# A mixed softmax and linear-attention trunk: softmax-head steps re-dealt over the state chain, and one output sum moved behind the mean squares

### What does this kernel compute?

```python
def _rwkv7_step(state, inp):
    r_t, w_t, k_t, v_t, kk_t, a_t = inp
    sa = jnp.einsum('bhvk,bhk->bhv', state, -kk_t)
    state = (state * w_t[:, :, None, :] + sa[..., None] * (kk_t * a_t)[:, :, None, :]
             + v_t[..., None] * k_t[:, :, None, :])
    return state, jnp.einsum('bhvk,bhk->bhv', state, r_t)
...
        mix = jnp.concatenate([rms_norm(o_nsa, norm_nsa_out[l]), rms_norm(o_moba, norm_moba_out[l]), o_rwkv], axis=-1)
        x = x + g1 * (mix @ w_out[l])
```

### What was edited?

Three things change. The order of the steps in the four chunks becomes u0 S7 g0 T6 u1 O5 g1 T7 u2 V12 g2 V13 u3 O7, where V is the value product of a single head, so that V12 and V13 together are the former O6; `values` takes one head and is called twice for an O. VectorE makes the second of the two sums (yu1) after the mean squares and the normalising of the softmax outputs rather than before them. In the last layer one unread product is made in place of two.

```diff
--- before.py
+++ after.py
@@ -112,18 +112,8 @@
         p += 1
     order += [("w1", 0), ("S", p), ("T", p - 1), ("tw", 0), ("O", p - 2)]
     p += 1
-    for c in range(NCH):
-        order += [("u", c)]
-        if c == 0:
-            order += [("S", p), ("T", p - 1)]
-        elif c == 1:
-            order += [("T", p), ("O", p - 1)]
-        elif c == 2:
-            order += [("O", p)]
-        if c < NCH - 1:
-            order += [("g", c)]
-            if c == 0:
-                order += [("O", p - 2)]
+    order += [("u", 0), ("S", p), ("g", 0), ("T", p - 1), ("u", 1), ("O", p - 2), ("g", 1), ("T", p), ("u", 2)]
+    order += [("V", 2 * p - 2), ("g", 2), ("V", 2 * p - 1), ("u", 3), ("O", p)]
     assert p == PAIRED - 1
     order = [(k, n) for k, n in order if k not in "STO" or n >= 0]
     if l < DEPTH - 1:
@@ -149,6 +139,8 @@
         return [("ub0", "a"), ("ub1", "a"), ("ta0", "a"), ("ta1", "a")]
     if kind == "u":
         return [(f"u{n}{b}", "v") for b in range(2)]
+    if kind == "V":
+        return [(f"O{n}", "v")]
     if kind == "g":
         return [(f"g{n}s", "v")]
     return [(f"{kind}{2 * n + h}", "a" if kind == "T" else "v") for h in range(2)]
@@ -1008,18 +1000,16 @@
                         pe.wait_ge(s_ex, l * 16 + 2 * p + h + 1)
                         transposes(l, f"T{2 * p + h}", [(n * P, S_of[p % 2][:, h, n * P:(n + 1) * P]) for n in range(3)])
 
-                def values(p):
-
-                    for h in range(2):
-                        u = 2 * p + h
-                        _, _, _, v, _ = head_of(u)
-                        b = fill(l, f"O{u}")
-                        emptied(l, f"T{u}")
-                        hold()
-                        PTs = PT_of[p % 2][:, h]
-                        mm(b[:, 0:HD], PTs[:, 0:P], v(0), start=True, stop=True)
-                        mm(b[:, HD:2 * HD], PTs[:, P:2 * P], v(0), start=True, stop=False)
-                        done(f"O{u}", mm(b[:, HD:2 * HD], PTs[:, 2 * P:3 * P], v(1), start=False, stop=True))
+                def values(u):
+
+                    _, _, _, v, _ = head_of(u)
+                    b = fill(l, f"O{u}")
+                    emptied(l, f"T{u}")
+                    hold()
+                    PTs = PT_of[u // 2 % 2][:, u % 2]
+                    mm(b[:, 0:HD], PTs[:, 0:P], v(0), start=True, stop=True)
+                    mm(b[:, HD:2 * HD], PTs[:, P:2 * P], v(0), start=True, stop=False)
+                    done(f"O{u}", mm(b[:, HD:2 * HD], PTs[:, 2 * P:3 * P], v(1), start=False, stop=True))
 
                 emptied(l, "qk4")
                 for kind, n in mixed_steps(l):
@@ -1032,6 +1022,8 @@
                     elif kind == "T":
                         scores_T(n)
                     elif kind == "O":
+                        values(2 * n), values(2 * n + 1)
+                    elif kind == "V":
                         values(n)
                     elif kind == "x":
                         pe.wait_ge(s_mask, l * len(LEVELS) + n + 1)
@@ -1118,7 +1110,7 @@
                     done(f"yu{c2}", last)
                 next_rows(2)
                 if l == DEPTH - 1:
-                    unread("mT0", 2)
+                    unread("mT0", 1)
                 pe.wait_ge(s_o, l + 1)
                 srcs = [lambda t, i=i: onsa[:, t, i * P:(i + 1) * P] for i in range(3)] \
                     + [lambda t, i=i: omob[:, t, i * P:(i + 1) * P] for i in range(2)]
@@ -2079,8 +2071,8 @@
                                                              scale=-SCALE, scalar=3e38, op0=ALU.add, op1=ALU.min,
                                                              accum_out=amx[:, t, j:j + 1])
                             free(ins)
-                    elif kind == "O":
-                        for u in (2 * n, 2 * n + 1):
+                    elif kind in "OV":
+                        for u in (2 * n, 2 * n + 1) if kind == "O" else (n,):
                             branch, h = head_of(u)[4]
                             b = take(f"O{u}")
                             d(v.reciprocal(awt[:, u, :], asm[:, u, :]))
@@ -2127,10 +2119,13 @@
                 drained(dve, l, "O15")
                 dve.sem_inc(s_on, 1)
                 drained(dve, l, "ys1")
-                for c2 in range(2):
+                def y_sum(c2):
+
                     b = take(f"yu{c2}")
                     y4 = yT.rearrange("p i (t c s) -> p c t i s", t=TB, c=2)[:, c2]
                     free(tt(y4, b[:, 0:RW].rearrange("p (t i s) -> p t i s", t=TB, i=3), y4, ALU.add))
+
+                y_sum(0)
                 mean_square(1, 2, [(2, 4, NSA_W), (4, 6, MOBA_W)])
                 for t in range(TB):
                     d(ts(onsa[:, t], onsa[:, t], stat[:, 2 + t:3 + t], None, ALU.mult))
@@ -2139,6 +2134,7 @@
                     if t == 0:
                         d(ins)
                 ins.then_inc(s_o, 1)
+                y_sum(1)
 
                 drained(dve, l, "yu1")
                 yf, sf, rf_ = (z.rearrange("p i t -> p (i t)") for z in (yT, ysq, big[:, 5]))
```

### Where does the old version spend its time?

The page is one execution under the profiler, slowest core; times in us unless marked ns, Lnnn a source line. Parts: engine busy times, 40 slices in busy tenths (PEclk is TensorE's granted clock), DMA queues, the critical chain, the costliest instruction groups (busy, mean ns, idle before and its releaser), DMA issues. The chain is left out here.

```text
span 915.8 us, 15899 instructions
## 1 busy us (share of the span) xinstructions
PE 834.3 (91%) x5983; PEld 623.3 (68%) x5983; DVE 648.9 (71%) x1280; ACT 383.9 (42%) x686; POOL 66.2 (7%) x75
## 2 busy tenths in 40 slices
PE   3899799989989789999989999999989879999994
PEld 0587565579864467778767876568885466787873
DVE  2354786556546789999948779755536579999974
ACT  2101111144333576777722011124522358778751
POOL 0000221130000100000000023032000010000000
PEclk9899699999889899999999999999969989999997
DMA  8999875822021559999887976720000509999951
GB/s 318 376 312 304 302 219 185 307 81 77 3 94 60 216 187 356 345 359 364 276 304 226 328 266 211 276 93 3 3 2 1 183 3 306 366 360 352 367 204 47
DMA packets 135433, 197.76 MB, mean 216 GB/s; under 512 B 14272, under 2 KB 87730, under 8 KB 135346
## 3 DMA queue, kind: packets, MB, share of 16 engines
q1 hardware_dynamic: 134194, 195.50, 62.0%
q10 hardware_dynamic: 1152, 1.05, 0.5%
HBM read 194.44 MB, written 1.05 MB: 213 GB/s over the span
## 5 line engine op out<-in xcount | busy, mean ns | idle before, releaser
L2178 DVE TENSOR_TENSOR gate_up_low<-weight_ring,gate_up_high 128x1024 fp32r<-128x1024 f32 x128 | 150.3, 1219 | 10.8 <-ACT gate_up_high L1530 10.7
L1530 ACT ACTIVATE gate_up_high<-weight_ring 128x1024 fp32r<-128x1024 f32 x128 | 131.3, 1056 | 57.7 <-DMA weight_ring<-in_moe_w_up_dram 44.5
L1231 PE MATMUL bank<-gate_up_high,slot_T_high 128*128 128x512 f32 x256 | 103.8, 406 | 2.0 <-DVE gate_up_low L2178 1.4
L1232 PE MATMUL bank<-gate_up_low,slot_T_high 128*128 128x512 f32 x256 | 101.1, 395 | 0.0
L1233 PE MATMUL bank<-gate_up_high,slot_T_low 128*128 128x512 f32 x256 | 100.9, 394 | 0.0
L823 PE MATMUL bank<-activations_T,weight_ring 128*128 128x256 f32 x416 | 96.1, 395 | 5.2 <-DVE activations_T L1865 5.2
L842 PE MATMUL bank<-weight_ring,activations_T 128*128 128x384 f32 (+2 forms) x256 | 95.3, 527 | 0.0
L823 PEld LDWEIGHTS bank<-activations_T,weight_ring 128*128 128x128 f32 x416 | 82.5, 199 | 17.6 <-issue 5.5
L842 PEld LDWEIGHTS bank<-weight_ring,activations_T 128*128 128x128 f32 x256 | 48.9, 194 | 40.1 <-issue 15.8
L2178 DVE TENSOR_TENSOR down_low<-weight_ring,down_high 128x1024 fp32r<-128x1024 f32 x64 | 75.6, 1223 | 0.0
L1536 ACT ACTIVATE down_high<-weight_ring 128x1024 fp32r<-128x1024 f32 x64 | 67.7, 1058 | 13.8 <-DMA weight_ring<-in_moe_w_down_dram 13.8
(11 more groups left out here) (348 smaller groups left out, 1381.6 us busy)
## 6 DMA issues: line engine op xcount, KB each, us to landing
modulation_ring<-in_w_mod_dram SPq DMA_DIRECT2D x44, 1024.0 KB, 5.6
weight_ring<-in_moe_w_gate_dram SPq DMA_DIRECT2D x64, 512.0 KB, 4.8
weight_ring<-in_moe_w_up_dram SPq DMA_DIRECT2D x64, 512.0 KB, 6.0
weight_ring<-in_moe_w_down_dram SPq DMA_DIRECT2D x32, 1024.0 KB, 6.1
weight_ring<-in_w_in_dram SPq DMA_DIRECT2D x9, 2048.0 KB, 11.4
weight_ring<-in_w_out_dram SPq DMA_DIRECT2D x4, 2048.0 KB, 10.1
weight_ring<-in_w_mod_dram SPq DMA_DIRECT2D x4, 1024.0 KB, 11.9
weight_ring<-in_w_in_dram SPq DMA_DIRECT2D x2, 1608.0 KB, 8.9
```

Source lines behind the costliest of these rows:

```text
L1231: mm(out_, a_hi, b_hi, start=start, stop=False)
L1232: mm(out_, a_hi, b_lo, start=False, stop=False)
L1530: A(parts(gu_hi[j], 4 * c)[part], parts(ring[:, j], 4 * c)[part], ACT.Copy).then_inc(s_guhi[c], 1)
L2178: tt(lo, w, hi.bitcast(F32), ALU.subtract).then_inc(lo_sem, 1)
```

### What were the times without the change?

| what | before |
|---|---|
| time, median of 3 runs | 914.77 us (914.35 to 915.92) |
| the profiled execution's own time, and its span | 917.86 us, 915.8 us |
| TensorE busy, share of the span | 834.3 us, 91% |
| VectorE busy | 648.9 us, 71% |
| ScalarE busy | 383.9 us, 42% |
| TensorE's granted clock, mean over the span | 0.952 |

### Did it help?

New time over old: 0.9862, so faster.

The changed kernel takes 903.25 us (median of 4 runs, 899.46 to 903.91) beside 915.12 us of the kernel before: ratio 0.9862, 95% interval 0.9833 to 0.9890. That is 12 us faster. The forecast was 908.0 us, 6.8 us faster, so the direction is as forecast, but the gain is nearly twice as large and the time lies just under the range.

A forecast was written before the change was run, and what follows sets the result against it. In the chain neither TensorE nor VectorE was taken as full, each waiting for the other; behind it TensorE runs without slack. Gains of 2.8 + 1.5 + 1.9 + 0.6 = 6.8 us gave 908.0 us, range 903.5 to 912.5.

The forecast's parts named there:

- The clock: State chain, both layers: fewer gaps delay the clock's fall; of some 2.5 us slow-stretch cost per layer, 1.5 us in all.
- Useful work in the waits: State chain: moved pieces fill TensorE's waits, winning half of 2.6 us idle, put at 1.4 us a layer, 2.8 us.
- The earlier norms and the lost unread product: Behind the chain: transposes start earlier, by 0.6 us in the first layer and 1.9 us in the second.
- That all of it reaches the end: From chain to output projection: TensorE's work follows without slack, so all terms, 6.8 us, shorten the whole time.
- The way to a slower time: Transposes, head sums, start of output projection, both layers: clock stays at half, 917 us; chance of slower 0.06.

### Why the direction was right and the size wrong

The forecast was a gain of 6.8 us; measured were 11.9 us. The main cause of these 12 us is TensorE's clock. Before the change, TensorE had three waits of under 1 us each near the end of the state chain: 0.93 us before the third chunk's step, 0.94 before the fourth's, 0.77 before the output products. Its granted clock was 1.00 up to the first of them and fell to 0.50 shortly after it, 1.3 us after the third chunk's step began in the first layer and 0.4 us after in the second; the other two waits came when it had already fallen. Lines of the first layer before the change: the same two products on either side of the fall, then the work behind the second and the third wait.

```profile
246.61 0.43 PE L1020 MATMUL bank<-attention_room 128*128 128x64 f32 x2
...
247.38 0.64 PE L1020 MATMUL bank<-attention_room 128*128 128x64 f32 x2
...
252.19 1.15 PE L1081 MATMUL bank<-rwkv_state,rwkv_T 64*64 64x64 f32 x12 [0.94 <-DVE rwkv_state L2124]
...
254.09 2.83 PE L1105 MATMUL bank<-rwkv_T,rwkv_state 64*64 64x64 f32 x48 [0.77 <-DVE rwkv_spare L2119]
```

Behind the chain the clock stayed at 0.50 up to 257.5 us in the first layer, and all the way to the transposes of the normalised outputs in the second. The averages of the four stretches (chain and behind it, first layer, then second) were 0.81, 0.81, 0.78 and 0.50. With the new order they are all 1.00. Filling those three waits with products that nobody reads, in the old order, also made all four 1.00, and saved 0.8% of the time (0.5% to 1.1%, some 7 us), where the whole change saved 1.4%; the trace has 9.91 us in these stretches. No useful work moved in that run, so this part is the clock's alone.

Point by point:

- **The clock, counted as 1.5 us in both layers together: this is the step that failed.** It is worth 9.91 us by the traces, 4.81 us in the two chains (37.39 us down to 32.58 us) and 5.10 us behind them (20.32 us down to 15.22 us), and some 7.3 us by the times. Two things went wrong in the sum. The cost of the slow stretch was read from one window of 8 us in the first layer and taken as some 2.5 us in each layer, half of what it was: the clock was still 0.50 in the whole stretch of 11.16 us behind the second layer's chain. And of these 5.0 us only 1.5 us was counted, as the fall of the clock was expected to come later, where it went away altogether. The 9.91 us are those of one execution of each kernel: with the old chain and only the norms and the unread product changed, the clock fell again, and the two chains took 35.79 us in place of 37.39 us.
- **Useful work in the waits, counted as 2.8 us: under-sized, but the mechanism was right.** At full clock, the new order takes 14.25 us from the first chunk to the output products, the old order with unread products in its waits 16.29 us. That is 2.04 us in each layer, 4.1 us in all, of which 0.5 us is lost again behind the chains. (Half of the 2.6 us of waits, which the forecast meant to count, would have been 1.3 us a layer; it used 1.4 us.)
- **The earlier norms and the lost unread product, counted as 0.6 and 1.9 us: right for the old order, too much for the new one.** With these two edits alone, in the old order, the transposes came 0.80 and 1.71 us earlier after the chain. But that gain was itself a matter of the low clock: at full clock the two unread products take 1.98 us, not 3.78 us, and end before the normalised outputs are there. With the new order the two edits bring only 0.46 and 0.93 us, and the unread product nothing: with it put back, the trace has 42.91 us for the four stretches, beside 42.92 us. The edits alone showed no difference that the time resolves (ratio 1.0010, interval 0.9983 to 1.0038), and the new order without them had 0.9866 beside 0.9862 with them. Terms read from a stretch at half clock were added to a term that removes the half clock, so they were counted in part twice.
- **That all of it reaches the end: nearly right.** The stretches lose 14.79 us (9.91 us by the clock, 3.57 us by useful work in the waits, 1.31 us by the other two edits) and the span 14.0 us. What the span doesn't show was lost behind the second layer's transposes, where 0.84 us more went by in the last layer's routing. The lines are the unread products ahead of the ranking, the first products that gather tokens, and a later one of these, before and then after:

```profile
729.59 2.82 PE L1193 MATMUL bank<-shape_constants 128*128 128x512 f32 x6
...
738.00 1.19 PE L1219 MATMUL bank<-permutation,normalised_high 128*128 128x512 f32 x2 [4.63 <-DVE permutation L2264]
...
743.25 0.39 PE L1207 MATMUL bank<-permutation,normalised_high 128*128 128x512 f32 x1
```

```profile
714.29 4.52 PE L1185 MATMUL bank<-shape_constants 128*128 128x512 f32 x6
...
722.72 1.19 PE L1211 MATMUL bank<-permutation,normalised_high 128*128 128x512 f32 x2 [3.81 <-DVE permutation L2260]
...
728.79 0.39 PE L1199 MATMUL bank<-permutation,normalised_high 128*128 128x512 f32 x1
```

In the changed kernel's execution the clock fell during the unread products, and they took 4.52 us instead of 2.82 us. That cost nothing: the gathering waits for VectorE, and begins 8.43 us after their start, beside 8.41 us. From there to the later product shown it is 6.07 us beside 5.25 us, as the clock was back at 1.00 only 6.0 us into the gathering (4.2 us before). That these falls come from the change is not shown.

- **The way to a slower time, a clock that stays at half through the transposes: it went the other way.** The clock never left 1.00 between the first chunk and the transposes, with one unread product or with two.

The Trainium skill, page "TensorE: Matmul & The Clock Gate", section "What's actually happening", says that the array runs at either 1.2 or 2.4 GHz, by its recent activity, and the section "A second HAM failure mode: psum-queue depth-cycling" tells of a kernel whose short idle times between groups of matmuls made the clock go back and forth. The traces here agree with both: 48 output products took 2.83 us at 0.50 before and 1.61 us at 1.00 after, and the clock fell in both layers although no wait of TensorE in the chain was as long as 1 us.

That the order of the steps brings nearly all of the gain is shown by these runs; what the earlier norms add at full clock shows in the traces alone. Which of the moved pieces it takes to hold the clock, the scores and transposes further ahead or the value products split in two, was not tried and stays open, and so does whether a product in the first of the three waits alone, the only one ahead of the fall, would do.

### What carries over to other kernels?

When TensorE's granted clock falls in a stretch, look at how far the low clock reaches behind the wait after which it fell, layer by layer, and price all of that, not only the waits. A product that nobody reads, put into each short wait, is a cheap test of what the clock is worth there; useful work from elsewhere then gives that and the wait as well. Terms that were read at the low clock shrink once it is gone, so they must not be added at full size.

### What did the runs show of the hardware that was not expected?

Of the three waits, only that of 0.93 us stands ahead of the fall of the clock, in both layers: in the half microseconds from 246.5 us and from 670.0 us the granted clock was still 1.00, in those from 247.5 us and from 671.0 us it was 0.50. With a product that nobody reads, or useful work, in that wait and the two behind it, it stayed at 1.00.

How the clock came back differed between the layers. In the first it was 1.00 again from 257.5 us on, in the middle of the products of 64 columns that make the recurrence's output. In the second the same kind of products, and then two unread products, 11.16 us in which the trace shows TensorE busy without a break, all went by at 0.50, and it rose only during the transposes, at 691.0 us. What made the difference is not shown.
